# Modulation weights awaited alone with filler products at the start, and decode scores interleaved with the dense products

## The edit

At the start, the first piece of `w_early` gets a semaphore of its own, and `partial(0)` waits for it alone; ScalarE and VectorE wait for x and `w_kv` of that piece by a count of 32. Three runs of small filler products (10, 10 and 16 instead of 12) stand ahead of `partial(0)`, ahead of `columns(0)` and behind it. In the middle, the two halves of `output(1, ...)` are put apart by a score half, `output_s(0, ...)` moves from ahead of the scores to between them, `partial(17)` moves behind the last score half, and `columns(17)` and `gate_rows(17)` move between gate and up products. VectorE's order follows. The first gate and up products then each stand about two of 8 tiles later against the decode steps between them. Sums and sizes are the same.

```diff
--- before.py
+++ after.py
@@ -99,7 +99,7 @@
 S_AT = [H * sum(NQ[:kb]) for kb in range(NT + 1)]
 
 
-WARM = (12, 10)
+WARM = (10, 10, 16)
 
 
 class Order:
@@ -231,8 +231,8 @@
 
         w_in = [sem(f"w_in{j}") for j in range(RING)]
         x_in = [sem(f"x_in{k}") for k in range(KD)]
-        c_in, xo_in, xn_in, small_in, norm_in, late_in, uk_in, pt_in = (sem(n) for n in (
-            "c_in", "xo_in", "xn_in", "small_in", "norm_in", "late_in", "uk_in", "pt_in"))
+        c_in, first_in, xo_in, xn_in, small_in, norm_in, late_in, uk_in, pt_in = (sem(n) for n in (
+            "c_in", "first_in", "xo_in", "xn_in", "small_in", "norm_in", "late_in", "uk_in", "pt_in"))
         const_ok, idx_ok, sum32_ok, cT_ok = sem("const_ok"), sem("idx_ok"), sem("sum32_ok"), sem("cT_ok")
         ada_sum, row_out, bc_sum, bc_out, mod_sum, mod_out = (sem(n) for n in (
             "ada_sum", "ada_row_out", "gate_bc_sum", "gate_bc_out", "mod_sum", "mod_out"))
@@ -311,7 +311,7 @@
         QLAT = ((0, 1), (5, 6))
         SCORE_BANKS, TOP_BANK = (3, 4, 5, 6), (7, 2)
         ACC = ((3, 5), (4, 6))
-        VALUE_BANK, S_NEW_BANK, WOS_CONV_BANKS = 3, 6, (4, 5)
+        VALUE_BANK, S_NEW_BANK, WOS_CONV_BANKS = 3, 6, (2, 3)
         D_BANKS, J_BANK, P_BANKS = (4, 5, 6, 7), 0, (0, 4)
         D_SUM, D_OUT = 6, 7
         WO_BANKS, GU_BANKS = (0, 1), (2, 3)
@@ -359,7 +359,7 @@
                 sp.dma_start(c_raw[:], io["c_cols"]).then_inc(c_in, 16)
                 sp.dma_start(b_cols[:], io["b_cols"]).then_inc(c_in, 16)
                 for k in range(KD):
-                    sp.dma_start(w_early[k].rearrange("p k n -> p (k n)"), io["w_early"][k]).then_inc(x_in[k], 16)
+                    sp.dma_start(w_early[k].rearrange("p k n -> p (k n)"), io["w_early"][k]).then_inc(x_in[k] if k else first_in, 16)
                     sp.dma_start(uT[:, k], io["x_cols"][:, k]).then_inc(x_in[k], 16)
                     sp.dma_start(w_kv[:, k], io["w_kv"][:, k]).then_inc(x_in[k], 16)
                 load("ada", 8)
@@ -475,7 +475,7 @@
 
                 for k in range(KD):
                     row_of_sums(k)
-                    act.wait_ge(x_in[k], 48)
+                    act.wait_ge(x_in[k], 48 if k else 32)
                     act.wait_ge(mod_out, k + 1)
                     act.activation(uT[:, k, 0:512], uT[:, k, 0:512], ACT.Copy, scale=modT[:, KD + k, 0:1]).then_inc(u_act, 1)
                 act.dma_start(page_rows[:], io["page_rows"]).then_inc(pt_in, 16)
@@ -599,10 +599,10 @@
                 row_of_sums(16)
                 root_of_variance(0)
                 normalise(0)
-                row_of_sums(17)
                 normalise(1)
                 modulate_x1(0)
                 modulate_x1(1)
+                row_of_sums(17)
 
                 def silu(n):
                     act.wait_ge(gu_sum, n + 1)
@@ -670,7 +670,10 @@
 
                     wide = P if n < ADA_EARLY else 512
                     if n < ADA_EARLY:
-                        pe.wait_ge(x_in[n], 48)
+                        if n:
+                            pe.wait_ge(x_in[n], 48)
+                        else:
+                            pe.wait_ge(first_in, 16)
                         wait(pe, mod_out, n)
                     else:
                         wait_chunk(pe, "ada", n)
@@ -715,7 +718,9 @@
                             last.then_inc(kv_sum, 1)
 
                 partial(0)
+                keep_warm(WARM[1])
                 columns(0)
+                keep_warm(WARM[2])
                 for k in range(KD - 1):
                     if k:
                         partial(k + 1)
@@ -983,13 +988,10 @@
                         last = pe.matmul(ps[64 * (h % 2):64 * (h % 2) + 64, VALUE_BANK, h // 2 * P:(h // 2 + 1) * P],
                                          w_uv[:, k, h * VD:(h + 1) * VD], o_latT[:, k, h], start=k == 0, stop=k == KV - 1)
                 last.then_inc(valued, 1)
-                output(0, 1).then_inc(wo_sum, 1)
-                output_s(0, 0, WOS_CONV_BANKS[0])
-                output_s(0, 1, WOS_CONV_BANKS[1])
                 for k in range(KV):
                     pe.matmul(ps[0:1, S_NEW_BANK, 0:H], sT[:, KQ + k:KQ + k + 1], q_lat_s[:, k], start=k == 0, stop=False)
                 pe.matmul(ps[0:1, S_NEW_BANK, 0:H], sT[0:ROPE, KQ + KV:], qr_sT[:], start=False, stop=True).then_inc(snew_sum, 1)
-
+                output(0, 1).then_inc(wo_sum, 1)
 
                 def score_half(n):
 
@@ -1020,27 +1022,27 @@
                 pe.wait_ge(quad_ok, 1)
                 pe.wait_ge(kr_turned, 1)
                 pe.wait_ge(snew_out, 1)
-                pe.wait_ge(wos_out, 2)
                 score_half(0)
                 pe.wait_ge(mix_attn, 1)
-                for half in range(2):
-                    output(1, half).then_inc(wo_sum, 1)
+                output(1, 0).then_inc(wo_sum, 1)
                 score_half(1)
+                output(1, 1).then_inc(wo_sum, 1)
+                output_s(0, 0, WOS_CONV_BANKS[0])
                 score_half(2)
+                output_s(0, 1, WOS_CONV_BANKS[1])
                 pe.wait_ge(wo_read, 2)
                 partial(16)
                 score_half(3)
                 columns(16)
-                partial(17)
+                score_half(4)
                 gate_rows(16)
-                score_half(4)
-                columns(17)
                 score_half(5)
-                gate_rows(17)
                 turn_x1(0)
                 score_half(6)
                 turn_x1(1)
                 score_half(7)
+                partial(17)
+                pe.wait_ge(wos_out, 2)
 
                 def gate_up(n, tiles):
                     for k in tiles:
@@ -1053,21 +1055,24 @@
                     if KD - 1 in tiles:
                         last.then_inc(gu_sum, 1)
 
-                gate_up(0, (0, 1, 2))
+                gate_up(0, (0,))
                 pe.wait_ge(j_top, 1)
                 pe.wait_ge(u2_out, KD)
                 pe.transpose(ps[0:1, J_BANK, 0:P], top_col[:, 0:1], ident[:]).then_inc(j_turned, 1)
-                gate_up(0, (3, 4))
+                columns(17)
+                gate_up(0, (1, 2))
                 pe.wait_ge(j_rep, 1)
                 pe.matmul(ps[:, J_BANK, 256:257], top_rep[:].rearrange("p i h -> p (i h)"), ones[0:1, 0:1], start=True, stop=True).then_inc(j_col, 1)
-                gate_up(0, (5, 6, 7))
+                gate_up(0, (3,))
+                gate_rows(17)
+                gate_up(0, (4, 5))
                 pe.wait_ge(bc_out, 4)
                 for a in range(2):
                     pe.wait_ge(p_d_ok, a + 1)
                     for t in range(8):
                         last = pe.transpose(ps[:, P_BANKS[a] + t // 4, t % 4 * P:(t % 4 + 1) * P], p_d[:, 8 * a + t].rearrange("p i r -> p (i r)"), ident[:])
                     last.then_inc(p_d_turned, 1)
-                gate_up(1, (0, 1))
+                gate_up(0, (6, 7))
                 pe.wait_ge(pT_d_ok, 2)
                 pe.wait_ge(pv_clear, 1)
                 for g in range(NG):
@@ -1076,7 +1081,7 @@
                         last = pe.matmul(ps[32 * c:32 * c + H, D_OUT, 0:KVR], pT_d[:, g // 2, 2 * (g % 2) + i // 8, i % 8], lat_rows[g][:, i],
                                          start=g == 0 and i < 4, stop=g == NG - 1 and i >= TOK - 4)
                 last.then_inc(d_weighed, 1)
-                gate_up(1, (2,))
+                gate_up(1, (0,))
                 pe.wait_ge(o_part_ok, 1)
                 pe.wait_ge(j_pnew, 1)
                 pe.matmul(ps[0:H, D_SUM, 0:KVR], sum32[:, 0:H], o_part, start=True, stop=False)
@@ -1084,19 +1089,19 @@
                 for a in range(2):
                     pe.matmul(ps[0:H, D_SUM, KVR:KVR + 1], sum32[:, 0:H], l_part[:, a:a + 1], start=a == 0, stop=False)
                 pe.matmul(ps[0:H, D_SUM, KVR:KVR + 1], p_new[:], lat_s[:, KVR:], start=False, stop=True).then_inc(j_sum, 1)
-                gate_up(1, (3, 4))
+                gate_up(1, (1, 2))
                 pe.wait_ge(j_norm, 1)
                 for k in range(KV):
                     last = pe.transpose(ps[:, D_OUT, k * H:(k + 1) * H], o_fin[:, k * P:(k + 1) * P], ident[0:H, 0:H])
                 last.then_inc(j_oT, 1)
-                gate_up(1, (5,))
+                gate_up(1, (3,))
                 pe.wait_ge(j_oT_out, 1)
                 for h in range(H):
                     for k in range(KV):
                         last = pe.matmul(ps[64 * (h % 2):64 * (h % 2) + 64, D_OUT, 64 + h // 2:65 + h // 2], w_uv[:, k, h * VD:(h + 1) * VD],
                                          oT_s[:, k, h:h + 1], start=k == 0, stop=k == KV - 1)
                 last.then_inc(j_val, 1)
-                gate_up(1, (6, 7))
+                gate_up(1, (4, 5))
                 pe.wait_ge(mix_s_ok, 1)
                 output_s(1, 0, 0)
                 output_s(1, 1, 1)
@@ -1137,30 +1142,31 @@
```

(31 more changed lines are left out.)

## The computation

```python
def run_layer(x, c, pos, conv_prefix, attend, lw):
    mod = (jax.nn.silu(c) @ lw['w_ada'] + lw['b_ada'])[:, None, :]
    sh_a, sc_a, g_a, sh_f, sc_f, g_f = jnp.split(mod, 6, axis=-1)
    cos, sin = rope_tables(pos, x.dtype)
    u = x * (1 + sc_a) + sh_a
    gb, conv_in, qn, qr, lat, kr = project(u, lw['w_in'], lw['g_q'], lw['g_kv'], lw['w_uq'], cos, sin)
    conv_out, conv_state = short_conv(conv_prefix, conv_in, gb, lw['conv_w'])
    attn_out = attend(qn, qr, lat, kr)
    a = jnp.concatenate([conv_out, attn_out], axis=-1) @ lw['w_o']
    x = layer_norm(ALPHA * x + (1 + g_a) * a, lw['ln1_g'], lw['ln1_b'])
    u = x * (1 + sc_f) + sh_f
    f = (jax.nn.silu(u @ lw['w_gate']) * (u @ lw['w_up'])) @ lw['w_down']
    x = layer_norm(ALPHA * x + (1 + g_f) * f, lw['ln2_g'], lw['ln2_b'])
    return x, lat, kr, conv_state
...
def mla_sample(q_nope, q_rope, latent, k_rope, lat_past, kr_past, w_uk, w_uv):
    ...
    s_past = (jnp.einsum('bqhr,bkr->bhqk', q_lat, lat_past)
              + jnp.einsum('bqhd,bkd->bhqk', q_rope, kr_past)).astype(jnp.float32) * SM_SCALE
```

## The kernel as it stood

| | |
|---|---|
| time, median of 3 runs | 382.31 us (380.5 to 382.98) |
| time of the profiled execution | 380.25 us |
| its span on the slowest core | 378.4 us (the cores: 371.0 to 378.4) |
| TensorE busy | 354.4 us, 94% |
| VectorE busy | 202.8 us, 54% |
| DMA, slices 2 to 14 of 40 | busy share 9 tenths or more, 297 to 339 GB/s |
| chain of waits | TensorE 89%, VectorE 4%, DMA 2%, ScalarE 2% |
| w_early, x, w_kv pieces | 512, 512 and 144 KB each |
| waits of TensorE | 3.7 us for the first w_kv piece, 2.7 us once for a turned latent half, 2.5 us for the constants |

### Its profile

One profiled execution on the slowest core, in us unless ns is written; L12 is line 12 of the kernel. 1 busy time (PEld: TensorE's weight loads), 2 busy tenths in 40 slices (PEclk: granted clock), 3 DMA queues, 4 the chain that ended last, 5 costly groups with the idle time before them and its releaser, 6 DMA issues.

```text
span 378.4 us, 5815 instructions; the slowest of 8 cores (371.0 to 378.4 us)
## 1 busy us (share of the span) xinstructions
PE 354.4 (94%) x2400; PEld 207.3 (55%) x2400; DVE 202.8 (54%) x426; ACT 75.9 (20%) x179; POOL 32.3 (9%) x47
## 2 busy tenths in 40 slices
PE   5699999999999998999999799999999999999991
PEld 4367655869846454555454355454544444466671
DVE  1012208767823246348455650035888998099955
ACT  1122232623032142210104045012111011210000
POOL 1000002006000006421100000240000000000000
PEclk9599999999999898999999899998999999999998
DMA  6999999999999999647587400372799999957001
GB/s 156 309 317 328 329 318 314 316 297 321 326 334 339 327 348 331 234 171 307 215 293 253 197 2 2 132 226 87 261 308 324 341 352 354 333 197 305 2 0 56
DMA packets 12447, 94.25 MB, mean 249 GB/s; under 512 B 2307, under 2 KB 3972, under 8 KB 7428
## 3 DMA queue, kind: packets, MB, share of 16 engines
q1 hardware_dynamic: 9648, 80.59, 62.6%
q0 software_dynamic: 1472, 11.54, 9.0%
q10 hardware_dynamic: 1300, 1.75, 1.6%
HBM read 93.18 MB, written 0.69 MB: 248 GB/s over the span
## 4 chain that ended last, share of the span: by engine, by line
PE 89%; DVE 4%; DMA 2%; ACT 2%; issue 1%; SPq 0%; DVEq 0%; ACTq 0%
PE ps L1052 21%; PE ps L1180 10%; PE ps L699 9%; PE ps L777 6%; PE ps L683 6%; PE ps L891 4%; PE ps L875 4%; PE ps L1003 4%; PE ps L960 4%; DMA arena_y<-in_w_kv 2%; PE ps L1076 2%; PE ps L695 2%; PE ps L759 1%; PE ps L866 1%; DVE arena_y L1453 1%
## 5 line engine op out<-in xcount | busy, mean ns | idle before, releaser
L1052 PE MATMUL ps<-ring,u_own 128*128 128x512 f32 x176 | 82.2, 611 | 0.0
L1052 PEld LDWEIGHTS ps<-ring,u_own 128*128 128x128 f32 x176 | 32.2, 193 | 36.4 <-issue 36.3
L1267 DVE SCALAR_TENSOR_TENSOR arena_y<-ring,u_s,arena_y 128x512 f32<-128x512 f32 x63 | 47.4, 752 | 2.2
L1180 PE MATMUL ps<-ring,arena_y 128*128 128x256 f32 (+1 forms) x132 | 38.7, 452 | 0.0
L699 PE MATMUL ps<-arena_y,arena_x 128*128 128x288 f32 x128 | 37.3, 436 | 1.3 <-ACT arena_x L480 1.3
L1229 DVE TENSOR_REDUCE mod_tmp<-ps 128x8 f32<-128x32 f32 (+1 forms) x18 | 3.3, 181 | 58.6 <-PE ps L695 58.6
L1180 PEld LDWEIGHTS ps<-ring,arena_y 128*128 128x128 f32 x132 | 24.8, 191 | 11.3 <-issue 9.1
L699 PEld LDWEIGHTS ps<-arena_y,arena_x 128*128 128x128 f32 x128 | 24.0, 201 | 10.6 <-issue 2.7
L683 PE MATMUL ps<-ring,cT 128*32 128x512 f32 (+1 forms) x288 | 25.9, 483 | 3.7 <-DMA arena_y<-in_w_kv 3.7
L1267 DVE SCALAR_TENSOR_TENSOR arena_x<-ring,h_s,arena_x 128x1024 f32<-128x1024 f32 x21 | 27.0, 1285 | 1.1
L777 PE MATMUL ps<-u_own,ring 128*128 128x145 f32 (+1 forms) x192 | 23.9, 284 | 0.0
(11 more groups left out here) (336 smaller groups left out, 409.0 us busy)
## 6 DMA issues: line engine op xcount, KB each, us to landing
ring<-in_w_gu SPq DMA_DIRECT2D x11, 2048.0 KB, 14.7
ring<-in_w_ada SPq DMA_DIRECT2D x10, 2048.0 KB, 23.3
ring<-in_w_dn SPq DMA_DIRECT2D x5, 2048.0 KB, 11.6
ring<-in_w_conv SPq DMA_DIRECT2D x3, 2048.0 KB, 21.6
ring<-in_w_early SPq DMA_DIRECT2D x8, 512.0 KB, 11.7
arena_x<-in_x_cols SPq DMA_DIRECT2D x8, 512.0 KB, 12.3
ring<-in_w_wo SPq DMA_DIRECT2D x2, 2048.0 KB, 13.3
ring<-in_w_cq SPq DMA_DIRECT2D x1, 1536.0 KB, 32.0
```

Source lines behind the costliest of these rows:

```text
L1052: last = pe.matmul(ps[:, GU_BANKS[n % 2], :], u2T[:, k], w_gu[n][:, k], start=k == 0, stop=k == KD - 1)
L1180: return pe.matmul(ps[:, bank, 0:cols.stop - cols.start], hT[:, j], w_dn[j // 4][:, j % 4, cols], start=j == 0, stop=j == KF - 1)
L1267: last = ts(acc, w, s, None, ALU.mult) if first and j == 0 else stt(acc, w, s, acc, ALU.mult, ALU.add)
```

## Forecast, written ahead of the run

The prediction took TensorE, busy for 94% of the span, to bound the kernel. It summed 3.5 us (start) and 3 us (middle) to 6.5 us off 382.3 us, about 376 us, range 371 to 381 us.

## On the chip

Faster: a run takes 1.1% less time than it did.

| | before | after |
|---|---|---|
| runs | 380.5 to 383.7 us, median 382.6 | 376.61 and 379.59 us |
| ratio, 95% interval | | 0.989 (0.984 to 0.994) |
| span of the profiled execution, slowest core | 378.4 us | 374.8 us |
| spans of its cores | 371.0 to 378.4 us | 368.0 to 374.8 us |
| mean granted clock of its cores | 0.964 to 0.981 | 0.981 to 0.994 |

What follows compares the result with a forecast made beforehand.

Steps and rivals of the forecast that it cites:

- the waits of the middle: Middle: TensorE's wait for a turned half, slow scores behind it and smaller waits mostly go, 3 us off.
- the reason given for it: Middle: dense products between scores give VectorE time for its part, some 21 us against TensorE's some 31 us.
- The clock behind the waits: Middle: after the 2.3 us wait the next scores run at a lower clock, 3.44 us instead of 1.96 us.
- the start, put at 3.5 us: Start: earlier first projection and less time at the lower clock, limited to 3 to 4 us, counted as 3.5 us.
- the first projection start 2.5 us earlier: Start: with the weights awaited alone, the first projection starts near 11.8 us instead of 14.34 us.
- a part of the time lost at the lower clock: Start, up to 20 us: the 0.50 clock costs about 3.3 us, of which fillers save some.
- the gain stays: After the start: TensorE is slower per piece (4.3 us) than the DMA (3.7 us), so the gain stays.
- the pieces still on their way: Start: second and third pieces of x, at some 310 GB/s, hold TensorE and limit the gain to 3 to 4 us.
- only some 5 us: Behind the start: the lead of the stream, which may eat a part of the start's gain.
- The rival that the prediction named: Ring: first gate and up weights load some 10 us later; TensorE waiting, clock lost, no start gain: 387 us; slower 0.06.

## Review

### Why the prediction was right in its time and wrong in one term

**What made the kernel faster is the new order in the middle.** With that order alone, and the start as before, the kernel took 378.53 us against 382.94 (ratio 0.987, interval 0.982 to 0.991), as much as with the whole change (0.989, 0.984 to 0.994). The prediction said 376 us, with 371 to 381 us as the range; the two runs were 376.61 and 379.59 us. Faster by over 1% was forecast, and 1.1% came, with an interval that reaches down to 0.6%. That the time lay in the range is in part luck: of the 6.5 us forecast, 3.5 us were to come from the start, which brought nothing to the whole, and the middle brought more than its 3 us.

**Right: the waits of the middle.** The prediction took 3 us off there, out of some 5 us lost to a wait for a half that VectorE turns (2.7 us) and the lower clock behind it. After the change the 2.7 us is gone on all eight cores and a 0.7 us wait for ScalarE with it, while waits within the score halves that no data explains (see the last section) grew from 0.8 to 1.7 us in the mean of the cores. The mean span of the cores fell by 4.3 us with this part alone, so the term was somewhat too small. By the profiled executions it fell less: from modulation block 15 to the end by 2.7 us with the whole change and by 1.8 us with the new order alone.

**Half right: the reason given for it.** The prediction said that the dense products between the scores give VectorE the time that it lacks. VectorE did not lack time. On all eight cores of the kernel before it stood idle for 1.6 to 2.7 us just ahead of the transpose that TensorE then waited for. The transpose stood in VectorE's program behind the steps of modulation block 17, and these needed products that TensorE made directly ahead of the score half itself (they ended at 209.0 us on the slowest core). From there on 0.3 us of small steps and 2.3 us of transpose ran one after the other with TensorE standing still. The change takes block 17 out from between. That this chain is the cost is borne out by a kernel before whose transposes were cut to a quarter: the wait fell to 1.1 us, and the time to 0.990 (0.985 to 0.994). Its profiled execution did not show the gain, and a kernel with block 17 alone moved was not run, so how the total divides between this chain, the wait for ScalarE and the clock is not shown.

**The clock behind the waits is not settled.** From 180 to 215 us four of the eight cores had a stretch at the lower clock before and one after the change. But eight had one with the start part alone, where the waits for VectorE were as before, and four had one in a kernel with the new order and 1.75 MB fewer loaded early. With one profiled execution of each kernel, it is not shown that the new order takes the drops away.

**Wrong: the start, put at 3.5 us.** The prediction let the first projection start 2.5 us earlier, added a part of the time lost at the lower clock, and held that the gain stays because TensorE is slower per piece than the DMA. Three things were missed.

First, the added fillers stood in the way. ScalarE had scaled the first piece of x at 11.9 us (medians of the cores), as forecast, but TensorE ran fillers to 14 us, and the first projection started at 13.9 us as against 14.3 us before. With the early semaphore and without the added fillers it started at 11.7 us.

Second, the pieces still on their way held TensorE more than was allowed for. The fillers did raise the clock from 0.50 to 1.00 between 10 and 20 us, but TensorE then waited 1.3 us for the third piece of the projection weights, which landed after the third piece of x (19.3 and 17.0 us on the slowest core). So at the third block of scales the lead was 1.3 us (21.0 to 19.7 us). Without the added fillers, at the lower clock, the block started no later, at 19.3 us.

Third, and this is the step that failed for the whole: the gain does not stay. The eight pieces of x and weights are not the end of that stretch. Behind them modulation block 9 needs a 2 MB load that came in at 52.0 us (51.7 us in the kernel before), and the kernel before started block 9 at 52.0 us, on five of eight cores within 0.1 us of the landing. There was no slack to move into: after the change TensorE reached this point earlier, stood still up to 2.7 us, and the query product began at 60.7 us as against 60.6. The prediction had given the stream of weights a lead of "only some 5 us"; at this place it was nil.

**How it was shown.** The start part alone brought the third block forward by 1.2 us and the query product by nothing. With 1.75 MB fewer loaded ahead of block 9's weights they landed at 45.9 us, the wait went, and the query product of the changed kernel began at 59.1 us. The same cut gave the kernel before 0.6 us there, not 1.6 us. So the landing is what took the start's lead. Whether the lead would have lived to the end without it stays open: less traffic by itself shortened the kernel before as well (ratio 0.996, 0.991 to 1.000; mean span 2.4 us less), at least as much as the changed kernel's mean span (1.2 us).

**Not forecast:** the start part alone still took 0.4% off (ratio 0.996, 0.993 to 0.998), though nothing of it was left at the query product. In that kernel's trace the nameless waits in the score halves (see the last section) are absent. That this is the cause was only argued; it does not add to the gain of the middle, where such waits are back.

**The rival that the prediction named** did not come true. It had the first gate and up weights loaded some 10 us later, and TensorE waiting for them. They were indeed asked for later (198.3 us in place of 184.0 on the slowest core), but they landed at 208.9 us and were first used at 218.5 us, and no core's trace has a wait for them.

The Trainium skill, page "TensorE: Matmul & The Clock Gate", section "HAM oscillation — how this bites in real kernels", describes a TensorE that waits for loads, falls to the lower clock and runs its next products slowly. The trace agrees on the slowest core, which stood still for 2.71 us for block 9's weights: its granted clock fell to 0.50, and the block's 16 products took 2.41 us in place of 1.85. It does not on another core, which stood still for 2.67 us there and kept the clock of 1.00.

### What to carry to other kernels

Before an early gain is counted, list every load that the same stretch needs later, with its landing time beside the first use: where they coincide, as at 52.0 us here, an earlier start turns into a wait. Check fillers against the moment at which the operand is ready: here they ran 2 us past it. Where one engine waits for an operand that another prepares, look at what stands ahead of the preparing step in that engine's program: here it had been idle, and a step that needed a late product of the waiting engine stood first. Putting that step behind the last preparation, and other products between the uses, took a 2.7 us wait away at no cost in work. And look at all cores: before, the four cores with at most one low-clock stretch between the start and the end spanned 371.0 to 372.8 us and the four with two to four such stretches 376.6 to 378.4 us, a difference as large as what this change brought.

### What the runs showed of the hardware

The traces speak for a TensorE that waits for its own instructions. The waits within the score halves to which the profile puts no name cannot be waits for data, as all products of a half stand behind one semaphore, yet in the changed kernel one half broke off after 33 products and another after 58, and in the kernel before one after 26. Where a core has them, they fall on the same instruction as on the others: before, behind the 2683rd or the 2939th matrix instruction of the trace (products and weight loads), 256 apart, on five of the eight cores; after the change, behind the 3195th or the 3449th, 254 apart, on all eight. The queue of kind "instruction" moved 19 packets of 16 KB, and in the seven kernels that had such waits every one ended 1.1 to 1.6 us after a packet of that queue had landed. No run changed the instructions' loading alone, so the cause is argued from these three signs. In the score halves TensorE goes through 128 instructions in 1.9 us while gathers and weights fill the DMA queues (294 GB/s from 206 to 214 us). The waits cost 0.8 us in the mean of the cores of before and 1.7 us after, up to 3.3 us on one core; they are the largest idle time left in the middle.

The Trainium skill, page "Runtime: NRT & Kernel Launch", section "Instruction fetch mechanics", says that an engine's instructions are refilled in blocks of 16 KiB, 256 instructions, and calls the cost of a block's boundary "mostly hidden". The packets of 16 KB and the distances of 256 and 254 agree with the blocks. Hidden it was not here: the slowest core after the change stood still for 0.87 and 1.29 us at two of them.
